# Input mean squares from a second, token-major load on ScalarE instead of from TensorE matmuls, in an eight-core hybrid encoder layer

## The diff under test

For units 3 to 16 the mean square comes from a second load of the same tokens, token-major: four loads of 128 partitions x 1024 floats (`xq`; partition p holds tokens 4p to 4p+3, one for each load) into the space of `XSQ`, each squared in place on ScalarE with the sum accumulated into one column of `SU`. GpSimd adds epsilon and raises to the power -0.5 (`rr`), SyncE writes the 512 roots to a row in DRAM (`rw`) and reads it back broadcast to 128 partitions (`rd`) into `RB`, over the first half of the same space, and VectorE's `xn` takes it from there. TensorE's `ss` and `rb` and the unit's part of the Newton steps stay for units 0 to 2 only. The loads, roots and the load of `XT` get new places in the tables, and the five repeated tables are new throughout. The token-major input now has the halos.

```diff
--- before.py
+++ after.py
@@ -32,27 +32,27 @@
 PE_ORDER = """
-    rb@4 cv0@0 sc02@6 cv1@1 sc10@6 cv2@5 sb0@0 sc11@6 sb1 cv3@2 k@6 pv00@5 v@4 oa0@2 pv01@5 ob0
-    gl0@1 oa1@2 sc12@6 ob1 tr0@5 gl1@4 gv0@1 gv1@4 pv10@1 pv11@5 oa2@2 sc20@6 ob2 gl2@1 sc21@6 gv2@4
-    sc22@6 tr1@5 ss0@2 gl3@3 sc30@6 gv3@1 pv20@5 sc31@6 sb2 ss1 ga0@4 pv21@1 ss2 ss3 sb3 sc32@6 q0@3
-    ga1@6 tr2@1 q1@7 oa3@2 ob3 pv30@5 q2@4 lnm@0 lnr@1 ga2@6 q3@2 pv31@5 ga3@3 gc0@2 sc00+1@6 gc1@4
-    tr3@5 sc01+1@6 gc2@2 gc3@3
+    rb@3 cv0@4 sc02@0 cv1@5 sc10@6 sc11@0 cv2@4 cv3@5 sb0@0 sb1 oa0@6 ob0 k@1 pv00@2 pv01@4 v@5
+    gl0@1 oa1@2 sc12@6 ob1 gl1@4 tr0@5 sc20@6 pv10@1 gv0@2 pv11@4 gv1@6 oa2@2 ob2 gl2@1 sc21@2
+    sc22@6 gv2@5 gl3@3 sc30@4 sc31@6 sb2 sb3 gv3@1 ga0@4 sc32@6 pv20@5 tr1@0 q0@3 pv21@4 q1@6 oa3@0
+    ob3 ga1@3 pv30@7 lnr@1 lnm@0 q2@5 q3@2 ga2@4 pv31@5 ga3@3 gc0@2 tr2@6 gc1@4 sc00+1@0 sc01+1@6
+    tr3@5 gc2@2 gc3@3
 """
 ACT_ORDER = """
-    gct3-1 ex01 ya0 ex02 yb0 ya1 ex10 yb1 ex11 ya2 yb2 ya3 ke yb3 ve sq0 gt0 oq0 mt0 ex12 gt1 oq1
-    sq1 ex20 oq2 ex21 ex22 gt2 mt1 sq2 gt3 ex30 ex31 sq3 ex32 gat0 gat1 mt2 qe0 qe1 oq3 qe2 ta0 gat2
-    qe3 ta1 gat3 gct0 ex00+1 ta2 gct1 mt3 ta3 gct2
+    ex01 ya0 ex02 yb0 ya1 yb1 ex10 ex11 ya2 yb2 ya3 yb3 gct3-1 ke oq0 ve sq0 ex12 gt0 ex20 gt1 sq1
+    oq1 mt0 oq2 ex21 ex22 gt2 sq2 gt3 ex30 ex31 gat0 mt1 ex32 qe0 qe1 gat1 oq3 sq3 ta0 qe2 qe3 ta1
+    gat2 gat3 gct0 mt2 ta2 gct1 ta3 gct2 mt3 ex00+1
 """
 DVE_ORDER = """
-    xn0 y3-1 gcd2-1 xn1 xn2 gcd3-1 xn3 mu01 mu02 mu10 pd00 mu11 od0 pd01 of0 mu12 od1 gu0 pd10 of1
-    gu1 pd11 od2 of2 mu20 gu2 mu21 mu22 pd20 gu3 mu30 mu31 pd21 va vb gad0 mu32 vc vd gad1 pd30 od3
-    td0 td1 y0 gad2 pd31 td2 y1 gcd0 gad3 td3 of3 y2 gcd1 mu00+1 xs+1
+    y3-1 xn0 xn1 mu01 xn2 gcd2-1 xn3 mu02 od0 pd00 gcd3-1 mu10 pd01 of0 mu11 mu12 od1 gu0 pd10 gu1
+    mu20 od2 pd11 of1 gu2 mu21 va mu22 mu30 vb gu3 mu31 gad0 of2 vc mu32 vd pd20 od3 pd21 pd30 td0
+    gad1 td1 y0 td2 pd31 gad2 y1 td3 gcd0 gad3 of3 gcd1 y2 mu00+1 xs+1
 """
 POOL_ORDER = """
-    yp0 z3-1 yp1 ma00 yp2 op0 ma01 op1 ma10 ma11 op2 yp3 ma20 ma21 op3 ma30 z0 ma31 z1 z2
+    yp0 z3-1 yp1 op0 ma00 ma01 op1 yp2 op2 ma10 ma11 yp3 ma20 op3 ma21 z0 ma30 ma31 rr z1 z2
 """
 SP_ORDER = """
-    ldt st0 xl2 st1 xl3 st2 xl0+1 R st3 xl1+1
+    xq0 st0 xl2 xq1 xq2 st1 xl3 ldt xq3 st2 R xl0+1 st3 rw rd xl1+1
 """
@@ -105,9 +105,11 @@
 WINDOW_STAGES = ("sc", "ex", "mu", "pv", "pd", "ma", "tr", "mt", "cv", "ya", "yb", "yp", "sb", "lnr", "lnm",
                  "td", "ta", "y", "z")
 OUT_STAGES = ("oa", "ob", "od", "oq", "op", "of", "st", "xl")
-HALO_STAGES = ("rb", "xn", "k", "ke", "v", "ve", "gl", "gv", "gt", "gu")
+HALO_STAGES = ("xn", "k", "ke", "v", "ve", "gl", "gv", "gt", "gu")
 UNIT_STAGES = ("xs", "q", "qe", "ga", "gat", "gad", "gc", "gct", "gcd", "R")
-PREP_STAGES = ("ldt", "sq", "ss")
+PREP_STAGES = ("ldt", "sq")
+ROW_STAGES = ("xq", "rr", "rw", "rd")
+BY_ROWS = 3
 ROOT_STAGES = ("va", "vb", "vc", "vd")
@@ -131,6 +133,10 @@
                 x, lo, hi = p + 2, 1, n_win
             elif kind in PREP_STAGES:
                 x, lo, hi = p + 3, 0, n_win
+            elif kind in ROW_STAGES:
+                x, lo, hi = p + 3, BY_ROWS, n_win
+            elif kind in ("rb", "ss"):
+                x, lo, hi = p + (2 if kind == "rb" else 3), 0, BY_ROWS - 1
             elif kind in ROOT_STAGES:
                 x, lo, hi = p, -3, n_win - 1
             else:
@@ -170,7 +176,7 @@
         return nc.dram_tensor(name, list(shape), dt, kind="ExternalInput").ap()
     xT_d = din("xT", [17, 128, KC * 512])
-    xtok_d = din("xtok", [2, 4096, D])
+    xtok_d = din("xtok", [2, SEGT, D])
     kbias_d = din("kbias", [128, 2 * NTS])
     win_d = din("w_in", [128, KC * PW])
     ng_d = din("ng", [128, KC + 6])
@@ -181,6 +187,7 @@
     fg_d = din("fg", [1, D])
     ident_d = din("ident", [128, 128])
     id32_d = din("id32", [128, 32])
+    row_d = nc.dram_tensor("row", [1, 512], F32, kind="Internal").ap()
     y_d = nc.dram_tensor("y", [2, 4096, D], F32, kind="ExternalOutput").ap()
     pe_walk = walk(PE_FIRST, PE_ORDER, PE_LAST, n_win)
...
@@ -268,6 +275,7 @@
         RM = sb("RM", [128, 384], F32)
         XTOK = sb("XTOK", [128, 2, D], F32)
         SS = sb("SS", [128, 4], F32)
+        SU = sb("SU", [128, 4], F32)
@@ -282,6 +290,8 @@
         XR = R[:, :, :, :].rearrange("p a b c -> p (a b c)").bitcast(F32)[:, 0:KC * 512].rearrange("p (k c) -> p k c", k=KC)
+        XQ = XSQ[:, :, :, :].rearrange("p a b c -> p (a b c)").bitcast(F32)
+        RB = XQ[:, 0:512]
         X0 = PT[:, :, :, :, :].rearrange("p a b c d -> p (a b c d)")[:, 0:KC * 512].rearrange("p (k c) -> p k c", k=KC)
         def x_of(u):
...
@@ -338,6 +349,13 @@
         def release(stage):
             return free[use[stage][0]]
+
+        def normalised(engine, u):
+
+            if u < BY_ROWS:
+                released(engine, ("rb", u, ()))
+            else:
+                engine.wait_ge(s_xnd, u - BY_ROWS + 1)
         def kv_slot(u):
@@ -376,7 +394,7 @@
                     else:
                         if x >= 2:
-                            released(h, ("rb", 0 if x == 2 else x - 1, ()))
+                            normalised(h, 0 if x == 2 else x - 1)
                         h.dma_start(out=x_of(x)[:, :, :].rearrange("p k c -> p (k c)"),
                                     in_=xT_d[x, :, :]).then_inc(s_xr if x == 1 else s_xt, 16)
                 elif kind == "R":
@@ -401,8 +419,26 @@
                         h.wait_ge(stored, 16 * turn)
                     if 0 <= n - (4 * n_win - 6) < 4:
-                        released(h, ("rb", n_win, ()))
-                    h.dma_start(out=place, in_=xtok_d[n // 32, 128 * (n % 32):128 * (n % 32) + 128, :]).then_inc(loaded, 16)
+                        normalised(h, n_win)
+                    h.dma_start(out=place, in_=xtok_d[n // 32, 128 * (n % 32) + 128:128 * (n % 32) + 256, :]).then_inc(loaded, 16)
+                elif kind == "xq":
+                    p = ix[0]
+                    if p:
+                        h.wait_ge(s_usq, 4 * (x - BY_ROWS) + p)
+                    elif x == BY_ROWS:
+
+                        filled(h, ("ss", x - 1, (0,)))
+                    else:
+                        normalised(h, x - 1)
+                    at = 256 + 512 * ((x - 1) % per_seg)
+                    rows = xtok_d[(x - 1) // per_seg, at:at + 512, :].rearrange("(p f) d -> p f d", f=4)
+                    h.dma_start(out=XQ, in_=rows[:, p, :]).then_inc(s_xq, 16)
+                elif kind == "rw":
+                    h.wait_ge(s_ur, 2 * (x - BY_ROWS + 1))
+                    h.dma_start(out=row_d.rearrange("o (p f) -> p (o f)", f=4), in_=SU[:, :]).then_inc(s_rw, 16)
+                elif kind == "rd":
+                    h.wait_ge(s_rw, 16 * (x - BY_ROWS + 1))
+                    h.dma_start(out=RB, in_=row_d.to_broadcast([128, 512])).then_inc(s_rd, 16)
                 elif kind == "st":
                     n = 4 * x + ix[0]
                     place, _, stored, _ = tile_at(n)
@@ -455,7 +491,7 @@
                 stage = (kind, x, ix)
                 if x and first_proj.get(x) == stage:
-                    released(t, ("rb", x, ()))
+                    normalised(t, x)
                 for n in first_use.get(stage, ()):
                     t.wait_ge(s_w[n], 16)
                 if kind == "ss":
@@ -619,6 +655,12 @@
                     a.activation(out=esink[:], in_=esink[:], func=AF.Exp).then_inc(s_esink, 1)
                 elif kind == "sq":
                     p = ix[0]
+                    if x >= BY_ROWS:
+
+                        a.wait_ge(s_xq, 16 * (4 * (x - BY_ROWS) + p + 1))
+                        a.activation(out=XQ, in_=XQ, func=AF.Square, scale=1.0 / 32,
+                                     accum_out=SU[:, p:p + 1]).then_inc(s_usq, 1)
+                        continue
                     if x == 0:
                         a.wait_ge(s_x0[p], 16)
                     elif p == 0:
@@ -796,13 +838,17 @@
                             v.wait_ge(s_xsh, x + 1)
                         if x >= 2:
                             filled(v, last_proj[x - 1])
-                        filled(v, rb)
-                    P = PS[use[rb][0]]
+                        if x < BY_ROWS:
+                            filled(v, rb)
+                        else:
+                            v.wait_ge(s_xt, 16 * (x - 1))
+                            v.wait_ge(s_rd, 16 * (x - BY_ROWS + 1))
+                    P = PS[use[rb][0]] if x < BY_ROWS else RB
                     for kc in range(2 * ix[0], 2 * ix[0] + 2):
                         o = v.scalar_tensor_tensor(out=xn_of(x, kc, 128, 512), in0=x_of(x)[:, kc, :], scalar=ng[:, kc:kc + 1], in1=P,
                                                    op0=ALU.mult, op1=ALU.mult)
                     if ix[0] == 3:
-                        o.then_inc(release(rb), 1)
+                        o.then_inc(release(rb) if x < BY_ROWS else s_xnd, 1)
```

(15 more changed lines are left out.)

## The program it belongs to

```python
def hybrid_layer(x, norm_g, w_in, sink, dw_w, dw_b, ln_g, ln_b, w_out):
    h = rms_norm(x, norm_g)              # x * rsqrt(mean(x*x over D) + 1e-6) * g
    proj = h @ w_in                      # 1024 -> 2816
    q, k, v, g_attn, u_conv, g_conv = jnp.split(proj, SPLITS, axis=-1)
    attn = windowed_gqa(q, k, v, sink)   # 8 heads x 64, 2 kv heads, |t-s| <= 128, ALiBi, sink
    conv = conformer_conv(u_conv, dw_w, dw_b, ln_g, ln_b)   # GLU, depthwise 31, LayerNorm, swish
    mix = jnp.concatenate([attn * silu(g_attn), conv * silu(g_conv)], axis=-1)
    return x + mix @ w_out               # then one more rms_norm
# x_prompt (8, 4096, 1024), x_sample (2, 16384, 1024), D = 1024, float32
```

## Where the time went without the edit

| | before |
|---|---|
| time, median of 3 | 1214.01 us |
| profiled execution | 1214.56 us, span 1212.9 us on the slowest core (cores 1204.6 to 1212.9) |
| granted TensorE clock, mean | 0.990 to 0.991 on all cores |
| busy TensorE / its weight load | 1146.9 us (95%) / 552.4 us (46%) |
| busy VectorE, ScalarE, GpSimd | 856.6 us (71%), 688.9 us (57%), 277.9 us (23%) |
| DMA moved | 148.61 MB; main queue 138.75 MB, 37.4% of 16 engines' span |
| load of a 2 MB `XT` unit, issue to landing | 9.0 us |
| 512 KB `XTOK` load / store, issue to landing | 3.4 us / 2.7 us |
| square of 128x1024 of the input (L635) | 1054 ns, 64 times |

### Profiler output for the unedited kernel

The page is one execution under the profiler, slowest core; times in us unless marked ns, Lnnn a source line. Parts: engine busy times, 40 slices in busy tenths (PEclk is TensorE's granted clock), DMA queues, the critical chain, the costliest instruction groups (busy, mean ns, idle before and its releaser), DMA issues.

```text
span 1212.9 us, 28756 instructions; the slowest of 8 cores (1204.6 to 1212.9 us)
## 1 busy us (share of the span) xinstructions
PE 1146.9 (95%) x9548; PEld 552.4 (46%) x9548; DVE 856.6 (71%) x1610; ACT 688.9 (57%) x1029; POOL 277.9 (23%) x410
## 2 busy tenths in 40 slices
PE   2899999999999999999999999999999999999975
PEld 1544444444444444444444444444444444444432
DVE  4544857769586776858677695867769586776776
ACT  3436554757465475646547564654756465474752
POOL 4101211322212132221213222121322212132224
PEclk9899999999999999999999999999999999999988
DMA  9982325243343523334352333435243343503504
GB/s 214 204 148 89 92 105 144 106 130 84 139 110 129 155 105 124 90 140 109 135 149 105 128 86 140 109 130 154 105 128 86 140 109 129 155 36 117 163 5 174
DMA packets 61488, 148.61 MB, mean 123 GB/s; under 512 B 7456, under 2 KB 40480, under 8 KB 59168
## 3 DMA queue, kind: packets, MB, share of 16 engines
q1 hardware_dynamic: 58752, 138.75, 37.4%
q0 software_dynamic: 2016, 7.87, 4.0%
q10 hardware_dynamic: 576, 0.15, 0.1%
HBM read 85.66 MB, written 33.55 MB: 98 GB/s over the span
## 4 chain that ended last, share of the span: by engine, by line
PE 71%; DVE 10%; issue 7%; DMA 7%; ACT 3%; POOL 1%; DVEq 0%; ACTq 0%; POOLq 0%; SPq 0%
PE ps L431 16%; PE ps L442 15%; PE ps L576 14%; PE ps L543 8%; PE ps L493 7%; DMA sb_XT<-xT 4%; PE ps L512 4%; PE ps L523 3%; DMA sb_Wp<-w_in 2%; PE ps L484 2%; DVE sb_XTOK L955 1%; DVE sb_XN L802 1%; PE ps L532 1%; ACT sb_PT L680 1%; ACT sb_TH L730 1%
## 5 line engine op out<-in xcount | busy, mean ns | idle before, releaser
L431 PE MATMUL ps<-sb_XN,sb_Wp 128*128 128x512 bf16 x1152 | 269.0, 379 | 1.3 <-issue 0.2
L442 PE MATMUL ps<-sb_XN,sb_Wp 128*128 128x512 bf16 (+1 forms) x1024 | 231.0, 374 | 1.9 <-ACT sb_TH L664 1.3
L680 ACT ACTIVATE sb_PT<-ps 128x1024 bf16<-128x1024 f32 x188 | 191.7, 1021 | 70.7 <-PE ps L512 70.3
L431 PEld LDWEIGHTS ps<-sb_XN,sb_Wp 128*128 128x128 bf16 x1152 | 106.0, 98 | 133.2 <-issue 19.6
L1024 POOL TENSOR_TENSOR sb_MA<-sb_TO,sb_SGA 128x256 bf16<-128x256 f32 x128 | 91.8, 717 | 298.4 <-DVE sb_TO L861 296.1
L847 DVE TENSOR_TENSOR sb_PT<-sb_PT,sb_ET 128x1024 bf16<-128x1024 bf16 x192 | 141.9, 766 | 24.9 <-ACT sb_PT L680 24.9
L730 ACT ACTIVATE sb_TH<-sb_XTOK 128x1024 bf16<-128x1024 f32 x60 | 63.3, 1054 | 169.4 <-DVE sb_XTOK L955 135.3
L962 DVE SCALAR_TENSOR_TENSOR sb_XTOK<-sb_XTOK,sb_SS,sb_fgb 128x1024 f32<-128x1024 f32 x60 | 90.6, 1511 | 80.9 <-POOL sb_SS L1033 80.9
L442 PEld LDWEIGHTS ps<-sb_XN,sb_Wp 128*128 128x128 bf16 x1024 | 95.4, 98 | 111.8 <-issue 9.9
L576 PE MATMUL ps<-sb_Wo,sb_MTA 128*128 128x512 bf16 x512 | 133.8, 384 | 1.7 <-DVE sb_XT L955 0.7
L576 PE MATMUL ps<-sb_Wo,sb_MTC 128*128 128x512 bf16 x512 | 132.7, 382 | 0.0
(11 more groups left out here) (99 smaller groups left out, 1445.8 us busy)
## 6 DMA issues: line engine op xcount, KB each, us to landing
sb_R<-sb_HB SPq DMA_DIRECT2D x256, 135.0 KB, 3.3
sb_XT<-xT SPq DMA_DIRECT2D x15, 2048.0 KB, 9.0
sb_XTOK<-xtok SPq DMA_DIRECT2D x60, 512.0 KB, 3.4
y<-sb_XTOK SPq DMA_DIRECT2D x60, 512.0 KB, 2.7
sb_Wp<-w_in POOLq DMA_DIRECT2D x9, 512.0 KB, 27.8
sb_XT<-xT SPq DMA_DIRECT2D x4, 512.0 KB, 9.2
sb_R<-xT SPq DMA_DIRECT2D x1, 2048.0 KB, 17.2
sb_Wo<-w_out POOLq DMA_DIRECT2D x4, 512.0 KB, 28.9
```

The source lines that it names most:

```text
L431: m = t.matmul(P, lhsT=weight(kc, c0, 128), rhs=xn_of(stage[1], kc, x0, 512), start=(kc == 0), stop=(kc == KC - 1))
L442: m = t.matmul(out, lhsT=weight(kc, c0, 128), rhs=x, start=(kc == 0), stop=(kc == KC - 1))
L680: a.activation(out=PT[:, i % 2, kb, :, :], in_=PSA[:, b:b + 2, :], func=AF.Exp, scale=0.125, bias=kbias[:, kcol:kcol + 1] if edge else 0.0 ...
```

## Timing with the edit

Change in run time: +2.9%.

The kernel became slower: 1252.1 us (median of 4 runs, 1245.0 to 1272.8) beside 1213.8 us (median of 4), a ratio of 1.029 (95% interval 1.025 to 1.034). The forecast was 1199 us.

The account below looks back on a forecast made before the run. TensorE was taken to set the pace, the other engines having slack. From 1214.0 us, 17 us of removed sums and spreads were subtracted and 2 us of new waits added, giving 1199 us, range 1190 to 1211 us.

Parts of the forecast that it names:

- TensorE sets the pace, and what leaves it is gain: Steady windows, 300 to 1100 us: TensorE groups idle only 0.0 to 2.3 us each, so every microsecond of its program counts.
- The sums and the spread are worth 17 us of TensorE's time: TensorE, units 3 to 16: removing sums of squares and root spreading saves 1.0 to 1.4 us a unit; 17 us taken.
- The forecast's 14 to 20 us: TensorE's total saving over 14 units, from 1.0 to 1.4 us a unit.
- its reading of the timeline: TensorE: a quarter of the sums holds it 0.22 us, transposes ahead 0.33 us, of which an estimated 0.1 for shape change.
- The new tables were given no gain of their own: Repeated tables: the forecast sum, 1214.0 - 17 + 2, has no term for their new order.
- The row's transfers take 3 us each, and the chain ends near the end of a window: DMA queue behind a store: write and broadcast read estimated at 3 us each, chain ending near a window's end.
- Some 12 us of slack before the keys: Key projection needs the normalised unit only after four convolution stages and an output tile, some 12 us later.
- 2 us of new waits in all: New chain through the roots, write and read: 2 us allowed for new waits, added to the forecast time.
- its strongest rival: Row lands late, VectorE stands in order, TensorE waits 1.5 us or more in 14 windows: about 1219 us; slower 0.08.
- No price for the clock: TensorE after a wait: the forecast has no term for a slower clock, only 2 us of new waits.
- Extra traffic is harmless: DMA queue: 29 MB more on engines used 37%, with no time added for it in the sum.

## Review

### Why the prediction was wrong

The main cause of the slower kernel is the lateness of the row of roots. It goes through DRAM by a write and a read that are longer than forecast, and both stand in an in-order queue behind an output store. With units 3 to 16 scaled by a constant tile instead of the row (which leaves their normalisation out), so that nothing on VectorE waited for it, and every load, square, root and transfer kept, the kernel took 1169.9 us against 1251.0 us: the lateness costs 81 us, while the rest of the change gains 43 us on the kernel before. The same shows with the row in use: with only the place of the roots in GpSimd's table and of the two transfers in the queue's table changed, it took 1175.5 us.

Point by point:

- **TensorE sets the pace, and what leaves it is gain.** Right. Before the change its groups had at most 2.3 us of idle time each between 300 and 1100 us, and the idle time that came with the change became time of the kernel.
- **The sums and the spread are worth 17 us of TensorE's time.** About right as a busy time: the two groups went from 34.6 us (17.9 and 16.7) to 15.3 us (4.0 and 11.3), 19.3 us less. It was not timed alone. The forecast's 14 to 20 us do not quite follow from its own terms: the two busy times make 1.32 us a unit (18.5 us in all), but its reading of the timeline, with 0.1 us for a change of shape in each of four quarters, makes 4 x (0.22 + 0.1) + 0.33 = 1.61 us a unit (22.5 us in all).
- **The new tables were given no gain of their own.** Too low. With the late row's wait gone TensorE's busy time was 33.8 us below before (1113.1 against 1146.9) and its idle time 11.5 us below. Beside the removed sums and spreads, three groups whose work did not change fell: the scores from 74.8 to 64.4 us, the LayerNorm sums from 18.7 to 13.2, the convolution from 122.1 to 119.4, together 18.6 us (neighbouring groups overlap in time, so their falls do not add up exactly). With the tables of before and the row's wait gone they stayed at 74.4, 18.7 and 122.1 us. The new order puts matmuls of one shape next to each other (two score blocks, two LayerNorm sums, two convolution tiles), so the engine changes shape less often. The Trainium skill, in "TensorEngine Tiling (Array Packing)", section "Tiling Modes", says that changing the tiling mode drains TensorE; the three groups agree in direction, and no run here isolates the drain.
- **The row's transfers take 3 us each, and the chain ends near the end of a window.** This is the step that failed. In the window between 720 and 750 us, the write took 5.2 us until the read could be issued, and the read 7.2 us until VectorE started; the profile's median for the read is 6.9 us. Before that came two delays that were given nothing: 6.0 us until GpSimd's table reached the roots, and 3.1 us behind the store. The roots themselves took 1.7 us. From last square to scaling it was 23.2 us; over the 13 units after the first the median by core was 21.9 to 22.9 us.
- **Some 12 us of slack before the keys.** Missed in the same step. The window's first convolution matmul began at 733.1 and TensorE was ready for the keys at 745.0, so 12 us was the right distance, but the scaling had to fit inside it: it took 6.6 us, from 743.0 to 749.6. The row was needed by about 738.4 and came at 743.0.
- **2 us of new waits in all.** It was 58.0 us over 13 windows, 4.5 us each. The forecast named this very way as its strongest rival, at 1.5 us a window: the kind was right, the size a third of what came.
- **No price for the clock.** After such a wait TensorE ran at 0.50 of its clock, the 1.2 GHz level, and the key projection took 3.57 us instead of 1.89. Over the 13 windows these projections took 42.1 us where 13 of normal length take 24.6. Idle time of TensorE was therefore paid more than once: 82.5 us of span between the profiled runs with and without the wait are 55.1 us of idle time and 27.4 us more busy time for the same matmuls. Of the latter 17.5 us lie in these projections and 7.1 us in the two kinds of stage behind them (values 33.6 instead of 31.2 us, products with the values 70.5 instead of 65.8). The Trainium skill describes the two levels in "TensorE: Matmul & The Clock Gate", section "Part 1: The HAM clock gate": the throttled state is the default, and activity releases it. The trace agrees: 1.00 before the wait, 0.50 after it.
- **Extra traffic is harmless.** Right for what does not go through the row: the kernel that kept all of it and waited for no row was the fastest. It is 33 MB and not 29, as the row's broadcast read was left out. Landing times rose with it: the copies of `R` went from a median of 3.3 us to 5.1, the token loads from 3.4 to 5.3. Whether it also lengthens the row's own transfers is not shown.

Which part of the chain was worth what, by what was changed: the write alone ahead of the store left 13.5 us of waits (ratio 0.983 to before). Early roots alone took 1240.9 us, as the write still went out right behind the store, 10.8 us after the last square as before. Early roots with the write ahead, but the read still behind the store, left 17.0 us (ratio 0.981): the write went out some 4 us earlier, but the scaling began no earlier (18.4 to 19.6 us after the last square by core, 18.7 to 19.2 us with the write alone ahead). Early roots with both transfers ahead left 5.8 us (ratio 0.967). There the read went out earlier on some cores only, and not on the slowest; its landing was shorter on seven of eight, 3.7 to 7.0 us in the median instead of 6.0 to 7.9 us.

What stays open is how much of the write's and the read's length comes from the transfers around them, and why it differs between cores. With early roots alone two cores of the profiled execution had shorter transfers than the other six and took 1182.6 and 1190.5 us, where two others of their die took 1262.2 and 1261.4 us with the write issued equally late. A write of 2 KB took 5.2 us until the read could be issued behind one store, and 9.4 us close behind sixteen copies. The Trainium skill, in "DMA: Bandwidth & Descriptors", section "Queues, rings and completion order", says that descriptors of an engine's ring are consumed in order and that a transfer's completion lands only after every earlier write of that DMA engine. The two lengths fit that; no run took the copies away.

### What to carry to other kernels

When a value is moved off the bottleneck engine onto a path through DRAM, lay out the whole chain with the place of each link in the table of the engine that runs it, and set it against the moment the bottleneck wants the finished result, consumer's own work included. In an in-order queue of transfers, any transfer that waits for something else holds up all behind it (3.1 us for the write here). Put both halves of a dependent pair ahead of it, not just the first; here that took the waits from 17.0 to 5.8 us. Measure the landing of each half in the kernel itself: the write took 5.2 us and the read 7.2 us where 3 us each were assumed. And where the bottleneck is TensorE, price a recurring idle gap above its length, as the work behind it may run at half clock.

### What the runs showed of the hardware

- The clock did not fall after every gap. Behind waits of 3.5 to 6.0 us in the kernel after, the key projection took 2.4 to 3.6 us. With the write ahead of the store, one behind a wait of 3.48 us took its full-clock 1.89 us; with early roots as well, one behind a wait of 2.55 us took 2.49 us. The length of the gap alone does not tell the two apart.
- GpSimd's addition of epsilon on 128x4 values took 558 ns at its late place in the table and 236 ns at its early one; the power took 1042 ns at both, where on 128x1 values it takes 613 ns in the mean.
- A score group of two matmuls held TensorE for 0.32 us, from 737.95 to 738.27 in the run with the old tables. Two such groups back to back held it for 0.53 us, from 737.07 to 737.60 in the kernel after.
- The 256 KB broadcast read of the row landed after 6.0 to 7.9 us (median by core) when it was issued behind a 512 KB store, and after 3.7 to 4.8 us on six cores and 5.9 and 7.0 us on the other two when it was issued ahead of it. The two were profiled on different chips.
